# Weight tiles stored as two blocks of 4 KB rows instead of one block of 8 KB rows

## The diff under test

Each tile is stored as two blocks of 128 rows of 4 KB: block 0 holds columns 0 to 1023 of all 128 rows, block 1 columns 1024 to 2047. The transfer of a tile reads both blocks with one three-dimensional pattern into the same slot; in SBUF nothing changes. The last tile is still two transfers, which now read a contiguous block each. Bytes, order of the loads, waits and compute are the same.

```diff
@@ block.sync, the loop over the loads
-                rows, slot, full = weights[n * P:(n + 1) * P, :], raw[:, n % RING, :], raw_full[n % RING]
+                rows, full = weights[n * 2 * P:(n + 1) * 2 * P, :].rearrange("(c p) e -> p c e", c=2), raw_full[n % RING]
+                slot = raw[:, n % RING, :].rearrange("p (c e) -> p c e", c=2)
                 if n < len(LOADS) - 1:
                     sp.dma_start(slot, rows).then_inc(full, 16)
                 else:
 
-                    sp.dma_start(slot[:, 0:HALF], rows[:, 0:HALF]).then_inc(full, 16)
-                    sp.dma_start(slot[:, HALF:D], rows[:, HALF:D]).then_inc(last_full, 16)
+                    sp.dma_start(slot[:, 0, :], rows[:, 0, :]).then_inc(full, 16)
+                    sp.dma_start(slot[:, 1, :], rows[:, 1, :]).then_inc(last_full, 16)
@@ kernel, on the host
-        weights.append(np.empty((len(order) * P, d), np.float32))
+        weights.append(np.empty((len(order) * 2 * P, d // 2), np.float32))
         for j, load in enumerate(order):
-            weights[part][j * P:(j + 1) * P] = weight_tile(load, w_in, w_gate, w_o, w_mlp1, w2_part)
+
+            tile = weight_tile(load, w_in, w_gate, w_o, w_mlp1, w2_part)
+            weights[part][j * 2 * P:(j + 1) * 2 * P] = tile.reshape(P, 2, d // 2).swapaxes(0, 1).reshape(2 * P, d // 2)
```

## The program it belongs to

```python
h = _rms(x, norm1_g)
proj = h @ w_in          # split into qa, ka, va, qb, kb, vb, bg, cg, xc
out_a = chunked attention, 16 heads, clipped relative-position bias, QK-norm
out_b = differential attention, 8 heads, block-causal mask, QK-norm, sub-RMSNorm
out_c = bg * causal_depthwise_conv3(cg * xc)
g_a, g_b, g_c = split(sigmoid(h @ w_gate + b_gate))
x = x + (g_a * out_a + g_b * out_b + g_c * out_c) @ w_o
x = x + square(relu(_rms(x, norm2_g) @ w_mlp1)) @ w_mlp2
```

## The kernel as it stood

| | |
|---|---|
| time, median of 3 runs | 979.76 us (978.5 to 980.13) |
| time of the profiled execution | 978.8 us |
| its span, slowest core | 977.3 us (cores 970.5 to 977.3) |
| TensorE busy | 833.3 us (85%) |
| DMA queue of the loads | 44956 packets, 322.99 MB, 98.1% of 16 engines' span |
| HBM read | 322.18 MB |
| weight loads of 1024 KB | 303, median 20.0 us from issue to landing |
| chain that ended last | PE 56%, DMA 41% |

### Profiler output for the unedited kernel

The page is one execution under the profiler, slowest core; times in us unless marked ns, Lnnn a source line. Parts: engine busy times, 40 slices in busy tenths (PEclk is TensorE's granted clock), DMA queues, the critical chain, the costliest instruction groups (busy, mean ns, idle before and its releaser), DMA issues.

```text
span 977.3 us, 11088 instructions; the slowest of 8 cores (970.5 to 977.3 us)
## 1 busy us (share of the span) xinstructions
PE 833.3 (85%) x4300; PEld 409.2 (42%) x4300; DVE 157.6 (16%) x216; ACT 199.4 (20%) x444; POOL 33.2 (3%) x21
## 2 busy tenths in 40 slices
PE   3999999999999999999999999977666666666665
PEld 1655556434655565234565557562212121121121
DVE  2233322103323223122112021011000000000000
ACT  2241642413426433412121101100000000000000
POOL 0000100300000100100040000000000000000000
PEclk9999999999999999999999999999999999999999
DMA  8999999999999999899999999999999999999997
GB/s 270 342 324 334 346 344 329 339 339 347 333 343 343 337 337 318 256 304 335 343 341 337 337 337 332 340 342 342 331 342 341 342 335 342 344 331 345 331 345 246
DMA packets 45007, 323.70 MB, mean 331 GB/s; under 512 B 5014, under 2 KB 5142, under 8 KB 5916
## 3 DMA queue, kind: packets, MB, share of 16 engines
q1 hardware_dynamic: 44956, 322.99, 98.1%
HBM read 322.18 MB, written 0.26 MB: 330 GB/s over the span
## 4 chain that ended last, share of the span: by engine, by line
PE 56%; DMA 41%; ACT 1%; issue 1%; DVE 0%; SPq 0%; ACTq 0%; DVEq 0%
DMA raw<-weights_dram 40%; PE acc_own L364 19%; PE acc_win L364 6%; PE acc_win L389 5%; PE acc_win L390 5%; PE acc_win L391 5%; PE acc_win L493 3%; PE acc_win L378 3%; PE side L477 3%; PE side L478 2%; PE side L479 2%; PE side L402 2%; DMA x<-xw_dram 1%; PE side L451 1%; PE side L504 1%
## 5 line engine op out<-in xcount | busy, mean ns | idle before, releaser
L364 PE MATMUL acc_own<-raw,own_h 128*64 128x512 f32 x896 | 210.4, 606 | 6.9 <-DMA raw<-weights_dram 4.8
L364 PE MATMUL acc_win<-raw,kT 128*64 128x512 f32 x512 | 124.4, 602 | 67.5 <-DMA raw<-weights_dram 67.1
L958 DVE TENSOR_TENSOR w_lo<-raw,w_hi 128x1024 fp32r<-128x1024 f32 x64 | 78.0, 1225 | 210.1 <-ACT w_hi L702 210.1
L364 PEld LDWEIGHTS acc_own<-raw,own_h 128*64 128x64 f32 x896 | 60.2, 137 | 122.6 <-issue 121.2
L702 ACT ACTIVATE w_hi<-raw 128x1024 fp32r<-128x1024 f32 x64 | 67.1, 1057 | 180.5 <-PE acc_win L391 123.7
L389 PE MATMUL acc_win<-w_hi,hT_hi 128*128 128x512 f32 x256 | 103.4, 404 | 0.0
L390 PE MATMUL acc_win<-w_hi,hT_lo 128*128 128x512 f32 x256 | 100.0, 391 | 0.0
L391 PE MATMUL acc_win<-w_lo,hT_hi 128*128 128x512 f32 x256 | 99.8, 390 | 0.0
L364 PEld LDWEIGHTS acc_win<-raw,kT 128*64 128x64 f32 x512 | 36.0, 136 | 150.3 <-issue 150.3
L364 PE MATMUL acc_own<-raw,kT 128*64 128x512 f32 x256 | 62.0, 601 | 35.6 <-DMA raw<-weights_dram 35.5
L364 PE MATMUL acc_win<-raw,own_h 128*64 128x512 f32 x256 | 60.2, 611 | 6.4 <-DMA raw<-weights_dram 4.5
(11 more groups left out here) (136 smaller groups left out, 497.8 us busy)
## 6 DMA issues: line engine op xcount, KB each, us to landing
raw<-weights_dram SPq DMA_DIRECT2D x303, 1024.0 KB, 20.0
x<-xw_dram SPq DMA_DIRECT2D x2, 1024.0 KB, 9.0
raw<-weights_dram SPq DMA_DIRECT2D x2, 512.0 KB, 20.8
wide<-rel_near_dram SPq DMA_DIRECT2D x1, 768.0 KB, 17.0
x_own<-x SPq DMA_DIRECT2D x2, 256.0 KB, 20.2
consts<-consts_dram SPq DMA_DIRECT2D x1, 384.0 KB, 24.8
out_dram<-kT SPq DMA_DIRECT2D x1, 256.0 KB, 3.1
first<-first_dram SPq DMA_DIRECT2D x1, 113.0 KB, 2.8
```

The source lines that it names most:

```text
L364: done = nc.tensor.matmul(acc[h * CHUNK:(h + 1) * CHUNK, c * N:(c + 1) * N], stationary, moving[:, (h * cols + c) * N:(h * cols + c + 1) * N],
L958: nc.vector.tensor_tensor(w_lo[:, n % SPLIT, :], raw[:, slot_of("keys", i, k // 2), (k % 2) * HALF:(k % 2 + 1) * HALF], w_hi[:, n % SPLIT, ...
```

## Measured

Change in run time: +1.6%.

The kernel after the change takes 993.91 us (median of 8 runs, 992.93 to 995.29), the kernel before 978.96 us on the same chip (8 runs). The ratio is 1.0156, with a 95% interval of 1.0142 to 1.0171: slower, by 15 us or 1.6%. The forecast was 979 us, no change, with a range up to 991.

The account below looks back on a forecast made before the run. The prediction took weight stream and TensorE as nearly tied bounds, 3.08 us a load in both. The only term was the stream's rate, forecast unchanged, giving 979 us, range 964 to 991 us.

Parts of the forecast that it names:

- the stream bounds the last third, and TensorE the stage of keys and own steps with almost no slack: Last third: TensorE busy 129 of 200 us, DMA full at 340 GB/s; keys and own steps: TensorE busy 90 of 90.
- the price of 9 us for one per cent of rate: Whole kernel: a lower stream rate costs everywhere, about 9 us for one per cent, since TensorE's stretches have almost no slack.
- All engines stay full either way, which suggests that bytes and not packets are the limit: Weight stream: DMA engines full with 8 KB or 4 KB packets, so doubling the packets was forecast to change nothing.
- The forecast of no change: Whole kernel: same bytes at the same rate, 979 us; chance of landing within 0.2% was 0.31.
- The rate of 4 KB packets read from the tail: Last tile's two halves: 352 GB/s at share 1.03, then 236 at 0.71; 342 and 332 per unit share, against 340.
- the issues cost SyncE nothing that shows: Issue of the weight loads: doubling the packets costs SyncE nothing that shows.
- The strongest other way: Weight stream: a 4 KB packet costs over half an 8 KB one, 3.16 us a load, about 988 us; slower 0.34.

## Afterwards

### Why the prediction was wrong

The main cause: every packet takes its DMA engine about 9 ns beside its bytes, and the 16 engines of each core were full already. With packets of 4 KB in place of 8 KB a tile has 8 packets more on each engine, 8 x 9 = 72 ns (64 in the mean packets), which turns 3.08 us into 3.15 us and 340 GB/s into 333, and the kernel's 979.0 us into 993.9. With 4 KB packets from rows whose halves lie side by side the kernel took 991.7 us against 977.1 for the kernel before beside it (median of cores 0 to 3), so it is the size of the packets and not the second block in memory. With 2 KB packets it took 1028.3 us at 320 GB/s.

- **That the stream bounds the last third, and TensorE the stage of keys and own steps with almost no slack: right.** The stages moved as this says. Mean over the eight cores: the last matmul for the halo rows of the second convolution input, after 128 tiles, is 3.5 us later than before; the end of the values of attention A, after 200 tiles, 8.9 us; the end of the kernel 15.7 us. At 72 ns a tile the steps would be 9.2, 5.2 and 7.5 us (the last for 104 tiles); measured are 3.5, 5.4 and 6.8. The first stretch holds most of TensorE's stages, and about 5.7 of the 22 us vanished in its little slack. So the price of 9 us for one per cent of rate, 19 us for the 2.1% that were lost, was somewhat high.
- **"All engines stay full either way, which suggests that bytes and not packets are the limit": this is the step that failed.** A full engine says only that added work of the engine has no idle time to go into; it doesn't say that the work is bytes. The forecast of no change put the cost of 128 more packets a tile at nothing, and it was 8 x 9 ns on each engine. The mean packet of 8 KB takes 385 ns, 76 more than the median of 309, and this excess didn't take up the new cost: 609 ns for a tile before, 601 after.
- **The rate of 4 KB packets read from the tail (342 and 332 GB/s per unit of share, against 340, "no clear difference"): too coarse.** The effect is 2%, and those two windows differ by 3% from each other; the first of them reads 303 on core 0 of the same trace (294 GB/s at a share of 0.97). The same trace held 390 packets of 4 KB, most of them of the halved last tile, whose median is 159 ns against 309 for 8 KB: 9 ns for each packet could have been had before the change.
- **That the issues cost SyncE nothing that shows: wrong, but it didn't cost the time.** In the last third one issue went from 328 to 2843 ns. With six slots in the ring no issue there was held up (368 ns at the longest), and the change still cost 12.9 us (995.0 against 982.2), 334 GB/s against 341.
- **The strongest other way, a packet of 4 KB that costs more than half of one of 8 KB, 3.16 us a load and 988 us: the mechanism is what happened.** The packet costs 159 of 309 ns, and the load took 3.15 us. The sum came out 6 us short of 993.9 because it put only 24 us beside the tiles: 304 tiles at 3.149 us are 957 us of the 991 us span, and the other 34 us are the start, the last steps, the other loads and windows in which the stream is not full (the DMA share of core 2 after is 0.95 between 330 and 430 us); the measured time is 2.5 us above the span of the profiled execution. It also counted 305 tiles, as the account of the kernel before does; there are 304, 303 whole and one halved.

The Trainium skill, page "DMA: Bandwidth & Descriptors", section "Why small descriptors are slow (HBM only)", tells of a fixed overhead of some 3 cycles for each packet, and judges that joining consecutive descriptors into packets pays only up to descriptors of 256 B. The traces agree that there is a fixed cost for each packet they record, 9 ns; whether it is those cycles, no run here shows, and none joined descriptors. What they do show is that at 4 KB eight more packets a tile on each engine were still worth 15 us of this kernel. The Trainium skill, page "Perfetto Trace Analysis", section "DMA Optimizations", advises larger transfers, from 2 KB to 4 or 8 KB. These runs changed the contiguous pieces inside transfers of 1 MB, and agree in small steps: 320, 333 and 340 GB/s.

### What to carry to other kernels

Where the DMA share is 1.00, count the packets on each engine: a transfer's time is packets times a fixed cost, plus bytes, plus an excess (here some 600 ns of 3081 a tile). The first two can be read from the median records by size, the third from the means. Keep the contiguous run of a large stream as long as the tile allows, here 8 KB for each partition, and price a layout by the change in packets for each tile before arguing from the bytes. A long issue instruction, or SyncE's queue in the chain of waits, is no loss by itself; look whether the DMA share drops beside it, and take the hold-up away in a run of its own, as six slots did here.

### What the runs showed of the hardware

- The median packet takes 84 ns for 2 KB, 159 for 4 KB, 309 for 8 KB and 9 ns for 4 B: 9 ns and 75 ns for each 2 KB, on a straight line. The shortest are 81, 156 and 307 ns.
- The mean lies above that by nearly the same time for each tile: 609 ns with 8 KB, 601 with 4 KB and 588 with 2 KB (eight cores). The cause of this excess is open.
- With 8 slots in the ring and 4 KB packets SyncE was held up at its issues in the last third, 2843 ns for one; with 6 slots it was 368 ns. With 8 KB packets and 8 slots it was 328 ns. From 22.6 us to landing at 3.15 us a tile, an estimate of what was under way is seven tiles of 16 packets for each engine; with 2 KB packets, held up at 2980 ns an issue, it is five tiles of 32 (17.0 us at 3.28). What is full then, and how much it holds, these runs leave open.
- Six slots in place of eight cost the kernel before 5 us (982.2 against 977.1).
